# When the second half of expert 1's first weights is asked for in a mixture-of-experts layer

**Profiler page.** One profiled execution on the slowest core, in us unless ns is written; L12 is line 12 of the kernel. 1 busy time (PEld: TensorE's weight loads), 2 busy tenths in 40 slices (PEclk: granted clock), 3 DMA queues, 4 the chain that ended last, 5 costly groups with the idle time before them and its releaser, 6 DMA issues. The chain is left out here.

```text
span 1753.5 us, 24119 instructions
## 1 busy us (share of the span) xinstructions
PE 1689.2 (96%) x8776; PEld 1276.4 (73%) x8776; DVE 1441.5 (82%) x2045; ACT 941.7 (54%) x1218; POOL 159.7 (9%) x137
## 2 busy tenths in 40 slices
PE   7999999999999999999999999999999999999990
PEld 7768888877777777777778788877777777777760
DVE  6687958988789988678828986689898989898997
ACT  6533122133344555555566532277777777878762
POOL 1100000000000000000000000032212122222103
PEclk9999999999999999999999999999999999999995
DMA  5202132122354422412315941399999999999967
GB/s 210 72 1 85 54 111 88 61 84 73 108 189 131 139 69 67 144 55 67 127 37 211 331 170 66 141 375 392 404 389 402 395 404 396 402 396 399 404 273 287
DMA packets 77040, 359.82 MB, mean 205 GB/s; under 512 B 9020, under 2 KB 11612, under 8 KB 50588
## 3 DMA queue, kind: packets, MB, share of 16 engines
q1 hardware_dynamic: 67372, 325.14, 49.5%
q0 software_dynamic: 5888, 20.97, 3.6%
q10 hardware_dynamic: 3696, 12.59, 1.8%
HBM read 301.63 MB, written 55.99 MB: 204 GB/s over the span
## 5 line engine op out<-in xcount | busy, mean ns | idle before, releaser
L2798 DVE TENSOR_TENSOR wa_lo<-wa,w_hi 128x2048 fp32r<-128x2048 f32 x124 | 280.6, 2285 | 12.7 <-ACT w_hi L2682 11.7
L2682 ACT ACTIVATE w_hi<-wa 128x2048 fp32r<-128x2048 f32 x124 | 237.4, 1915 | 61.3 <-PE psum L2610 30.6
L1608 PE MATMUL psum<-h_hi,w_hi 128*128 128x512 f32 x510 | 210.7, 413 | 1.4 <-ACT gate_out L1270 0.9
L1608 PE MATMUL psum<-h_hi,w_lo 128*128 128x512 f32 x510 | 204.3, 401 | 0.0
L1608 PE MATMUL psum<-h_lo,w_hi 128*128 128x512 f32 x510 | 202.3, 397 | 0.0
L176 DVE MAX8 top<-sel 128x8 f32<-128x384 f32 (+5 forms) x192 | 171.3, 892 | 4.6
L174 DVE MATCH_REPLACE8 sel<-top,sel 128x384 f32<-128x384 f32 (+5 forms) x192 | 168.1, 876 | 0.0
L2806 DVE TENSOR_TENSOR wb_lo<-wd,w_hi 128x2048 fp32r<-128x2048 f32 x62 | 139.3, 2288 | 31.2 <-ACT w_hi L2692 31.2
L2578 PE MATMUL psum<-w_hi,xT_hi 128*96 128x512 f32 x508 | 162.8, 401 | 0.0
L2578 PE MATMUL psum<-wa_lo,xT_hi 128*96 128x512 f32 x512 | 160.5, 394 | 0.0
L2578 PE MATMUL psum<-w_hi,xT_lo 128*96 128x512 f32 x508 | 158.9, 394 | 0.0
(11 more groups left out here) (404 smaller groups left out, 3327.3 us busy)
## 6 DMA issues: line engine op xcount, KB each, us to landing
wa<-expert_up SPq DMA_DIRECT2D x128, 1024.0 KB, 21.6
wd<-expert_down SPq DMA_DIRECT2D x64, 1024.0 KB, 22.1
w<-w_gate SPq DMA_DIRECT2D x32, 512.0 KB, 4.1
gate_pre<-gate_out SPq DMA_DIRECT2D x64, 256.0 KB, 3.5
gate<-gate_pre SPq DMA_DIRECT2D x32, 512.0 KB, 6.2
ys<-yo ACTq DMA_DIRECT2D x31, 384.0 KB, 6.9
w<-w_T SPq DMA_DIRECT2D x18, 512.0 KB, 3.8
ys<-zeros SPq DMA_DIRECT2D x7, 1152.0 KB, 5.9
```

Of the source, the lines that this page charges most:

```text
L1608: ins = nc.tensor.matmul(psum[:, 7, :], w[:, k, :], x[:, k, half * 512:(half + 1) * 512], start=(n == 0), stop=(n == BURST - 1))
L2682: nc.scalar.activation(hi_a(i, j, q).rearrange("p c m n -> p (c m n)"), wa[j][q][:, :, :, :].rearrange("p c m n -> p (c m n)"), ACT.Copy). ...
L2798: nc.vector.tensor_tensor(wa_lo[j][q][:, :, :, :].rearrange("p c m n -> p (c m n)"), wa[j][q][:, :, :, :].rearrange("p c m n -> p (c m n)" ...
```

**Timings so far.**

| what | value |
| --- | --- |
| time, median of 3 runs | 1753.58 us (1753.31 to 1756.1) |
| time of the profiled execution | 1755.25 us |
| its span | 1753.5 us |
| TensorE busy (PE) | 1689.2 us, 96% |
| VectorE busy (DVE) | 1441.5 us, 82% |
| ScalarE busy (ACT) | 941.7 us, 54% |
| mean granted clock | 0.982 |
| loads of first weights, 128 of 1024 KB, median to landing | 21.6 us |
| DMA rate in the slices of the experts | mostly 389 to 404 GB/s |

**Task.**

```python
xs = xt[row_tok].reshape(n_blocks, MOE_BLOCK, d)          # gathered rows
def expert_block(args):
    xb, e = args
    return (jax.nn.silu(xb @ w1[e]) * (xb @ w3[e])) @ w2[e]
ys = lax.map(expert_block, (xs, block_e)).reshape(n_rows, d)
out = jnp.zeros((t, d), h.dtype).at[row_tok].add((ys * row_w[:, None]).astype(h.dtype))
```

**Change tried.** SyncE waits for the gathered rows of expert 1 to have landed before it asks for the pieces 2 and 3 of expert 1's first weights. Piece 1 is asked for as before.

```diff
@@ -1968,6 +1968,8 @@
                 s.load_a(sp, 0, 0, t // 2)
 
         for q in range(1, 4):
+            if q == 2:
+                sp.wait_ge(s.xg_in[1], 16)
             s.load_a(sp, 1, 1, q)
         for q in range(4):
             sp.wait_ge(s.a_used, q + 1)
```

**Predicted.** The prediction took TensorE to bound the kernel where the change acts, with DMA queues holding little reserve. About 4 us of lateness less 2.4 us of reserve left about 1.6 us; 1753.6 + 1.5 gave 1755.0 us, range 1752.7 to 1759.0.

**Outcome.** Run time stayed within half a per cent, up by 0.23%.

The changed kernel takes 1757.08 us, median of 20 runs (1753.26 to 1763.67); the kernel before, run beside it 20 times, has a median of 1753.87 us (1750.80 to 1756.19, and one run of 1898.54). The ratio is 1.0023 with a 95% interval of 1.0015 to 1.0031, so the change costs about 4.0 us (2.6 to 5.4; the ratio less 1, times 1753.9). The two medians by themselves differ by 3.2 us, inside that interval. The profiled execution took 1757.54 us with a span of 1755.7 us.

What follows compares the result with a forecast made beforehand.

Steps and rivals of the forecast that it cites:

- The loop is bound by TensorE with the queues close behind, and they never catch up: Expert loop: TensorE works without a gap from 1141 us; DMA queues just keep up at about 400 GB/s, never catching up.
- The gather lands earlier, and that brings nothing: Gather of expert 1: lands at 1145 to 1146 us, not 1149.3; no gain, as TensorE's timeline has its transposes only at 1151.7.
- All later weights are about 4 us late: Loads behind the gather: two pieces wait, 2 MiB or 5.2 us, less 1 us of earlier idling; lateness stays to the end.
- The deduction of 1 us: Before the second weights were asked for at 1146.3 us: the queue already idled some 1 us, taken off the 5.2 us.
- 2.4 us of reserve before TensorE feels it: Near 1650 us: low part of first second weights ready at 1658.1 us, wanted by TensorE at 1660.55 us, leaving 2.4 us.
- 1.6 us, felt once: TensorE in the loop: of 4 us late, about 1.6 us reach it, once, since its delay gives the loads room.
- The sum, 1755.0 us in a range of 1752.7 to 1759.0, and no change as the likeliest: Whole kernel: 1753.6 + 1.5 = 1755 us; chances faster 0.05, same 0.75, slower 0.20.
- The strongest way to slower: Before the experts: gather lands only near 1148 us, queue empty longer, stalls lower the clock; 1759 us; slower overall 0.20.

**Why the prediction came out as it did.**

The main cause of the 4.0 us (ratio 1.0023, 1.0015 to 1.0031) is that the DMA queues stand empty for about 5 us more than before ahead of the expert loop, and the loop has only about 1 us of reserve to make up for it. In the 12 us around it they move 2.0 MB where they moved 4.0 MB, and the difference is 4.9 us of traffic at 399 GB/s, the rate in the loop. From the first to the last expert TensorE then needs 542.6 us in place of 537.2 us. When every second expert loaded 0.5 MiB less, so that the queues could catch up, the same delay cost only 0.7 us in that loop. The 5.4 us are those of one execution of each kernel; why all runs together show 4.0 us is only in part known (see the gather below).

The steps of the prediction, one by one:

- **The loop is bound by TensorE with the queues close behind, and they never catch up.** Right, and shown: a load of first weights landed 20.0 us after its issue near expert 3 and 23.4 us at the end before; after, it is 25.6 to 26.1 us throughout.
- **The gather lands earlier, and that brings nothing.** Half right. It landed after 4.3 us and not 7.3 us. In the profiled execution of before the rows were there at 1149.3 us, 2.4 us before TensorE came to them. But in an execution of the kernel before that only loaded less, where the clock was granted in full around the start of the experts, TensorE did wait for the gather, by 1.27 us. So the change may save up to about that much in some executions, which would explain why all runs together show 4.0 us and not 5.4 us. How large it is on average was not measured, and this is not shown.
- **All later weights are about 4 us late (5.2 us for two pieces, less 1 us of idling that existed before).** Too small: by the bytes not yet moved it was 4.9 us at the start of the loop and 5.5 us when 38 us had passed since the last store of `h2`. The deduction of 1 us was mostly wrong, since that pause was still there: in the 2 us before the next weights flow the queues moved 102 GB/s, before and after alike. By the end of the loop the lateness was 6.5 us in the profiled execution.
- **2.4 us of reserve before TensorE feels it.** This is the step that failed. The reserve was read at one consumer, the low part of the second weights (ready at 1658.1 us, wanted at 1660.55 us). But in the timeline VectorE goes on behind that piece, without a pause, with five more operations, and of their results `hid` is the tightest for TensorE: ready at 1664.73 us, wanted at 1666.08 us, 1.35 us of reserve. In the changed kernel it is `hid` that TensorE waits for (20 waits), and the lateness less the loss in the loop came out at 1.0, 1.1 and 1.3 us with one, two and three of expert 1's pieces held back.
- **1.6 us, felt once.** Mis-sized by these two terms: 6.5 us of lateness less the 1.35 us read at `hid` is 5.2 us, and the loop lost 5.4 us in the traces; over all runs the cost was about 4.0 us. It isn't felt once either, but as 0.7 us at the start and then in waits of at most half a microsecond, from 1276 us to the end.
- **The sum, 1755.0 us in a range of 1752.7 to 1759.0, and no change as the likeliest.** The direction and the range held, and the middle was 2 us too low. A change of 0.23% is real here, and small enough to be called no change. But the added time was put at 1.5 us and is 4.0 us, so the range held by its width and not by the reading of the reserve. The strongest way to slower, a late gather and a clock pulled down by the stalls, isn't what happened: the gather landed 4.3 us after its issue, about as early as estimated, and the granted clock was 1.00 in all stretches of the loop.

The chain for `hid` on VectorE near the end of the loop, kernel before, timeline. The first number is the start, the second the length; TensorE takes `hid` at 1666.08 us:

```profile
1655.85 4.49 DVE L2806 TENSOR_TENSOR wb_lo<-wd,w_hi 128x2048 fp32r<-128x2048 f32 x2 [1.11 <-ACT w_hi L2692]
1660.26 0.95 DVE L2467 TENSOR_TENSOR xT_lo<-psum,xT_hi 128x768 fp32r<-128x768 f32 x1
1661.13 2.28 DVE L2798 TENSOR_TENSOR wa_lo<-wa,w_hi 128x2048 fp32r<-128x2048 f32 x1
1663.33 0.68 DVE L2792 TENSOR_TENSOR gl<-psum,gl 96x512 f32<-96x512 f32 x1
1664.04 0.69 DVE L2794 TENSOR_TENSOR hid<-psum,gl 96x512 f32<-96x512 f32 x1
...
1666.08 0.49 PE L2440 MATMUL psum<-ident,hid 96*128 96x96 f32 x4
```

The first row holds the low parts of both pieces of second weights (x2). Each row begins about where the one before it ends, so this is one unbroken chain. A delay of its first member moves all of it by as much, so the reserve is that of `hid` at its end.

The Trainium skill, page "DMA: Bandwidth & Descriptors", section "Issuing engines are not separate DMA queues", says that DMAs started from different engines share the same 16 DMA engines and interleave. The traces agree: the gather from GpSimd's queue took 7.3 us beside the weight loads of SyncE's queue and 4.3 us (4.0 to 4.3 us in the traces of all four kernels with the wait) when SyncE's queue was empty or nearly so. It bought 3 us for one transfer of 0.39 MB with 5 us for everything behind it.

**What to carry to other kernels.**

- Where a loop's loads take nearly as long as its compute, the time from issue to landing tells the reserve. If it grows along the loop, the queues are losing ground, and whatever they lose ahead of the loop is paid in it. Let them never stand empty before such a loop, even for a transfer that looks urgent.
- Read a reserve at the last result that is needed out of an engine's unbroken chain of operations, not at the first operation that the late data feeds.
- The cost of a late load can lie hundreds of microseconds from the edit, in waits too small to see one by one. Compare the rhythm of a repeated step in both traces.

**What the runs showed that I had not expected.**

The granted clock around the start of the experts differs between executions of the same code. In the profiled executions of before and after it was at 0.50, TensorE's lower level of 1.2 GHz, for some 8 us there, behind gaps in TensorE's work while the router's last numbers were made (0.94 us at 1134 us before). In the profiled execution of the kernel before with less to load, it was 1.00 in those stretches, although such a gap (0.56 us) is there too, so what decides it is open. There the stretch from the last store of `h2` to the first transposes of `hid` took 23.66 us and not 25.93 us, although a wait of 1.27 us for the gather came into it. The timeline of TensorE there:

```profile
1143.79 0.63 PE L2582 MATMUL psum<-w_hi,xT_lo 128*96 128x512 f32 x2
1145.69 0.88 PE L2434 MATMUL psum<-ident,xg 96*128 96x96 f32 x8 [1.27 <-DMA xg<-h_rows,tok_of]
```

Over 35 runs of the kernel before on one chip, those with a mean clock of 0.987 or 0.988 took 1748.8 to 1753.5 us and those with 0.981 or 0.982 took 1754.2 to 1758.0 us. So differences of one or two microseconds between single executions of this kernel say nothing, and the loss was read from the loop and from the ratios of many runs.
